# Recurrent part: one product of 128 columns in place of two of 64 for the decayed keys and the read vectors

## What was changed

The products of w0 with the decayed keys (banks g) and with the read vectors (banks r) have the same stationary operand. They become one product of 128 columns, whose moving operand is two stretches of 64 columns at a distance in the same memory: first the read vectors (in `SM`), then the keys (in `TL`). It runs at the place of the old g product. The two banks r are gone, the VectorE eviction of r (addition of the read vectors, into `RT3`) moves from step `ry` into step `gh`, between the evictions of g, and step `ry` keeps only the y0 products on TensorE and nothing on VectorE.

```diff
--- before.py
+++ after.py
@@ -282,8 +282,8 @@
 RW_BANKS = {
     "gate": (("zw", "act"), ("za", "act")), "ss": (("ss", "dve"),), "bo": (("bo", "dve"),), "bv": (("bv", "act"),),
     "am": (("am", 0, "act"), ("am", 1, "act")), "wz": (("wz", 0, "act"), ("wz", 1, "act")),
-    "gh": (("g", 0, "dve"), ("g", 1, "dve"), ("h", 0, "dve"), ("h", 1, "dve")),
-    "ry": (("r", 0, "dve"), ("r", 1, "dve"), ("y0", 0, "act"), ("y0", 1, "act")),
+    "gh": (("gr", 0, "dve"), ("gr", 1, "dve"), ("h", 0, "dve"), ("h", 1, "dve")),
+    "ry": (("y0", 0, "act"), ("y0", 1, "act")),
     "y": (("y", "dve"),), "cen": (("cen", "act"),), "var": (("var", "act"),), "zg": (("zg", "dve"),),
     "zgate": (("zzw", "dve"), ("zza", "dve"), ("zzg", "act")), "zsquare": (("zss", "dve"),), "zbo": (("zbo", "dve"),),
     "ztl": (("ztl", "act"),), "zsm": (("zsm", "dve"), ("zam", "dve")), "za2": (("za2", "act"), ("zbv", "act")),
@@ -1115,14 +1115,21 @@
                             last = mm(b[s, P * n:P * n + P], x[s, 4 * q + n, :], flat(kb[s, 4 * q + n, :, :]), True, True)
                     last.then_inc(filled, 1)
 
+            def reads_and_keys(i, m, h, k):
+
+                reads = SETS[i % 2] + 4 * C * (4 * h + k) + C
+                keys = SETS[i % 2] + 2048 + 3 * P * k + P + D * h
+                row = arena[BOTH[m], reads:reads + C]
+                return bass.AP(row.tensor, row.offset, [row.ap[0], [keys - reads, 2], [1, C]])
+
             def gh(i):
                 w, t = WZ[i % 2], TL[i % 2]
                 emptied(pe, ("wz", i, 1))
-                bs = [open_bank(pe, ("g", i, m)) for m in range(2)]
+                bs = [open_bank(pe, ("gr", i, m)) for m in range(2)]
                 for k in range(4):
                     for h in range(2):
                         for m in range(2):
-                            last = mm(bs[m][BOTH[h], D * k:D * k + D], w[BOTH[m], 4 * h + k, 0:D], t[BOTH[m], k, 1, D * h:D * h + D],
+                            last = mm(bs[m][BOTH[h], P * k:P * k + P], w[BOTH[m], 4 * h + k, 0:D], reads_and_keys(i, m, h, k),
                                       True, True)
                             if (k, h) == (3, 1):
                                 last.then_inc(filled, 1)
@@ -1141,14 +1148,6 @@
 
             def ry(i):
                 w, t, sm = WZ[i % 2], TL[i % 2], SM[i % 2]
-                bs = [open_bank(pe, ("r", i, m)) for m in range(2)]
-                for k in range(4):
-                    for h in range(2):
-                        for m in range(2):
-                            last = mm(bs[m][BOTH[h], C * k:C * k + C], w[BOTH[m], 4 * h + k, 0:D], sm[BOTH[m], 4 * h + k, 1, :],
-                                      True, True)
-                            if (k, h) == (3, 1):
-                                last.then_inc(filled, 1)
                 bs = [open_bank(pe, ("y0", i, m)) for m in range(2)]
                 for k in range(4):
                     for h in range(2):
@@ -1164,7 +1163,7 @@
 
             def ch(i, n):
                 if n == 0:
-                    emptied(pe, ("g", i, 1))
+                    emptied(pe, ("gr", i, 1))
                 if n == 0 and i % 2 == 0:
                     pe.wait_ge(st0_ready, i // 2 + 1)
                 else:
@@ -1175,7 +1174,7 @@
                 last.then_inc(filled, 1)
 
             def y(i):
-                emptied(pe, ("r", i, 1))
+                emptied(pe, ("gr", i, 1))
                 emptied(pe, ("ch", i, 6))
                 b = open_bank(pe, ("y", i))
                 for n in range(8):
@@ -1627,7 +1626,7 @@
                     link(dve.tensor_tensor(GA, KM, E2, ALU.mult))
                 if n == 1:
                     if i >= 2:
-                        emptied(dve, ("r", i - 2, 1))
+                        emptied(dve, ("gr", i - 2, 1))
                     dve.scalar_tensor_tensor(BE, THA, 1.0, KK, ALU.add, ALU.mult)
                     link(dve.tensor_tensor(v3(KRB[:, 1 + i % 2, :]), v3(RS), e1, ALU.mult))
                 if n == 2:
@@ -1664,9 +1663,11 @@
 
             def gh(i):
                 c, g = divmod(i, 2)
+                r0 = KRB[:, 1 + i % 2, :].rearrange("p (k t) -> p k t", t=P)
                 for m in range(2):
-                    b = wait_job(dve, ("g", i, m))
-                    dve.tensor_tensor(GS3[:, m:8:2], b[:, 0:256].rearrange("p (a b) -> p a b", b=D), bc(EYE2, 4),
+                    b = wait_job(dve, ("gr", i, m)).rearrange("p (k x) -> p k x", x=2 * C)
+                    dve.tensor_tensor(GS3[:, m:8:2], b[:, :, C:2 * C], bc(EYE2, 4), ALU.add)
+                    dve.tensor_tensor(RT3[:, :, C * m:C * m + C], b[:, :, 0:C], r0[:, :, C * m:C * m + C],
                                       ALU.add).then_inc(freed["dve"], 1)
                 if i:
                     emptied(dve, ("ch", i - 1, 7))
@@ -1676,13 +1677,6 @@
                                       bcl(DCC[:, c, 8 * g + m:8 * g + 8:2], D), ALU.mult).then_inc(freed["dve"], 1)
                 if g == 0:
                     dve.memset(ST[:, 0, :], 0.0).then_inc(st0_ready, 1)
-
-            def ry(i):
-                for m in range(2):
-                    b = wait_job(dve, ("r", i, m))
-                    r0 = KRB[:, 1 + i % 2, :].rearrange("p (k t) -> p k t", t=P)
-                    dve.tensor_tensor(RT3[:, :, C * m:C * m + C], b[:, 0:4 * C].rearrange("p (k t) -> p k t", t=C),
-                                      r0[:, :, C * m:C * m + C], ALU.add).then_inc(freed["dve"], 1)
 
             def ch(i, n):
                 c, g = divmod(i, 2)
@@ -1829,7 +1823,7 @@
                 dve.scalar_tensor_tensor(MXL[0][:, :, T:TOK], ZFO, XS, MXH[0][:, :, T:TOK], ALU.mult, ALU.subtract).then_inc(z_done, 1)
 
             steps = {"derive": derive, "place": place, "lshift": lshift, "ltanh": ltanh, "shift": shift, "ss": ss, "scan": scan, "km": km, "bon": bon, "fin": fin, "sm": score_products, "xi": xi,
-                     "lx": level_update, "gh": gh, "ry": ry, "ch": ch, "y": y, "fo": fo, "mxl": mxl, "zshift": zshift, "zgate": zgate,
+                     "lx": level_update, "gh": gh, "ch": ch, "y": y, "fo": fo, "mxl": mxl, "zshift": zshift, "zgate": zgate,
                      "zscan": zscan, "zsquare": zsquare, "zkm": zkm, "zbo": zbo, "zfin": zfin, "zsm": zsm, "zx": zx, "zws": zws, "zy": zy, "zst": zst,
                      "zfo": zfo, "zmxl": zmxl}
             def step(kind, *at):
```

## The program it belongs to

```python
def step(S, inp):
    r_t, w_t, k_t, v_t, kk_t, a_t = inp
    sa = jnp.einsum('bhij,bhj->bhi', S, -kk_t)
    S = (S * w_t[:, :, None, :] + sa[..., None] * (kk_t * a_t)[:, :, None, :]
         + v_t[..., None] * k_t[:, :, None, :])
    return S, jnp.einsum('bhij,bhj->bhi', S, r_t)
S_fin, y = lax.scan(step, wkv0.astype(jnp.float32), xs)
```

## Where the time went without the edit

| | before |
|---|---|
| time, median of 3 runs | 1617.14 us (1615.13 to 1619.14) |
| profiled execution: the run's time, and the span of its trace | 1617.14 us, 1617.1 us |
| TensorE matmul busy (PE) | 1525.0 us, 94% |
| TensorE weight load busy (PEld) | 1192.5 us, 74% |
| VectorE busy (DVE) | 1142.3 us, 71% |
| ScalarE busy (ACT) | 730.3 us, 45% |
| chain that ended last | PE 83%, DVE 11%, issue 3%, ACT 3% |
| mean granted TensorE clock | 0.979 |

### One profiled run, no edit

One profiled execution on the slowest core, in us unless ns is written; L12 is line 12 of the kernel. 1 busy time (PEld: TensorE's weight loads), 2 busy tenths in 40 slices (PEclk: granted clock), 3 DMA queues, 4 the chain that ended last, 5 costly groups with the idle time before them and its releaser, 6 DMA issues.

```text
span 1617.1 us, 41521 instructions
## 1 busy us (share of the span) xinstructions
PE 1525.0 (94%) x17667; PEld 1192.5 (74%) x17667; DVE 1142.3 (71%) x2453; ACT 730.3 (45%) x1286; POOL 269.9 (17%) x188
## 2 busy tenths in 40 slices
PE   6999999998998898889779999999999999999998
PEld 4586666665677676667558966888888888888887
DVE  3699999987877767787532889988888886000056
ACT  4743223114688646676552235555555554311200
POOL 2433221003221211122223100000000002322100
PEclk9999999998999799999989999999999999999999
DMA  8223112225530202120223201111222223721001
GB/s 301 64 79 132 53 57 83 92 92 184 172 93 21 74 23 61 37 64 8 69 96 106 103 33 53 53 53 64 94 80 80 93 80 120 301 76 53 27 30 79
DMA packets 53938, 138.84 MB, mean 86 GB/s; under 512 B 17658, under 2 KB 24570, under 8 KB 46426
## 3 DMA queue, kind: packets, MB, share of 16 engines
q1 hardware_dynamic: 52666, 135.13, 24.3%
q0 software_dynamic: 1088, 1.05, 0.2%
HBM read 106.44 MB, written 29.72 MB: 84 GB/s over the span
## 4 chain that ended last, share of the span: by engine, by line
PE 83%; DVE 11%; issue 3%; ACT 3%; DMA 0%; SPq 0%; DVEq 0%; ACTq 0%
PE bank L2633 79%; PE bank L2800 2%; DVE arena L2294 1%; PE bank L1092 1%; DVE arena L3016 1%; PE bank L1037 1%; DVE arena L2328 1%; DMA arena<-oht 0%; DVE arena L1611 0%; PE bank L1997 0%; DVE arena L1663 0%; DVE arena L1714 0%; DVE arena L2306 0%; DVE arena L3144 0%; DVE arena L1711 0%
## 5 line engine op out<-in xcount | busy, mean ns | idle before, releaser
L2633 PE MATMUL bank<-arena 64*64 64x64 f32 (+11 forms) x16960 | 1444.3, 277 | 76.4 <-issue 19.7
L2633 PEld LDWEIGHTS bank<-arena 128*128 128x128 f16 (+7 forms) x16960 | 1117.2, 120 | 400.4 <-issue 118.5
L3056 DVE TENSOR_SCALAR_CACHE_REDUCE arena<-arena 128x384 bf16<-128x384 f32 (+6 forms) x231 | 196.9, 917 | 1.2
L3187 POOL TENSOR_TENSOR arena<-arena 128x2048 f16<-128x2048 f32 x32 | 130.3, 4075 | 400.1 <-ACT arena L2843 388.0
L2842 ACT ACTIVATE arena<-arena 128x2048 f16<-128x2048 f32 x32 | 61.0, 1905 | 160.4 <-PE bank L2633 135.1
L2859 ACT ACTIVATE arena<-bank 128x352 f32<-128x352 f32 x72 | 33.1, 463 | 184.3 <-PE bank L2633 184.3
L1844 POOL TENSOR_TENSOR arena<-arena 128x512 f32<-128x512 f32 x40 | 54.7, 1376 | 233.7 <-PE bank L2633 106.7
L2488 POOL COPY arena<-arena 128x2 f32<-128x2 f32 x22 | 22.4, 1020 | 426.5 <-DVE arena L2428 326.6
L2459 DVE COPY arena<-bank 128x256 f32<-128x256 f32 x4 | 1.7, 425 | 121.5 <-PE bank L2633 121.5
L2151 ACT ACTIVATE arena<-arena 128x1024 f16<-128x1024 f32 x76 | 65.9, 937 | 35.8 <-DVEq L2319 35.8
L2206 ACT ACTIVATE arena<-bank 128x264 f32<-128x264 f32 x114 | 43.5, 390 | 78.9 <-PE bank L2633 78.9
(11 more groups left out here) (290 smaller groups left out, 1429.9 us busy)
## 6 DMA issues: line engine op xcount, KB each, us to landing
arena<-slabs SPq DMA_DIRECT2D x53, 1024.0 KB, 4.8
arena<-kcache SPq DMA_DIRECT2D x32, 256.0 KB, 4.3
arena<-vcache SPq DMA_DIRECT2D x32, 256.0 KB, 5.2
prw<-arena SPq DMA_DIRECT2D x42, 176.0 KB, 1.9
hd<-arena SPq DMA_DIRECT2D x11, 528.0 KB, 2.7
arena<-xt SPq DMA_DIRECT2D x8, 528.0 KB, 11.4
x1d<-arena SPq DMA_DIRECT2D x8, 512.0 KB, 2.6
arena<-x1d SPq DMA_DIRECT2D x1, 4096.0 KB, 19.4
```

The costliest lines, as they stand in the source:

```text
L2633: return nc.tensor.matmul(out, lhsT, rhs, start=start, stop=stop, skip_group_check=True)
L3056: last = dve.tensor_scalar(junk, a, s, None, op, ALU.add, accum_out=cnt[:, k:k + 1])
L3187: pool.tensor_tensor(WL[r].rearrange("p a b -> p (a b)"), STG[s], WH[r].rearrange("p a b -> p (a b)"), ALU.subtract).then_inc(slab_lo, 1)
```

## Forecast, written ahead of the run

TensorE's stream, in turn with a VectorE run, was taken to set the pace. Savings of 0.2 to 1.2 us over 8 items were judged unmeasurable: 1616.4 us, between 1612.5 and 1621.0, mostly run scatter.

## Measured

New time over old: 0.9938, so faster.

The kernel after takes 1606.63 us (median of 5 runs, 1606.19 to 1611.08) and the kernel before 1615.48 us (5 runs, 1614.49 to 1619.14). The ratio is 0.9938, with a 95% interval of 0.9920 to 0.9956: faster by 0.62%, some 9 us, where no change was forecast. The profiled execution after took 1611.08 us, with a span of 1609.4 us, so the two traces lie 7.7 us apart.

A forecast was written before the change was run, and what follows sets the result against it.

The forecast's parts named there:

- TensorE streams through the two steps without a gap: In steps gh and ry TensorE has no gaps, later waiting 0.93 us for VectorE, so its stream length counts.
- nothing else is a term above 1 us: Moved evictions, work shifted between gh and ry, and two banks fewer per item: no term above 1 us in all.
- The products: Merged g and r products: 1.09 us per item becomes 1.06; saving 0.03 to 0.15 us, 0.2 to 1.2 over 8 items.
- The strongest way to the other side: Merged records overlap no better than wz's, 60 ns each: 6.6 us more, 1623.8 us; slower was given 0.10.
- The moved evictions: VectorE's two read evictions, 0.75 us together, move into gh, fit its 1.57 us idle; the next chain product loses nothing.
- Work between gh and ry moves without moving the end: On TensorE gh grows by 0.5 us and ry shrinks equally; ScalarE's work moves between them, the end stays.

## Afterwards

### Why the prediction was wrong

**The main cause.** The kernel became 9 us faster because TensorE's instruction blocks came in time, not because its products became shorter. TensorE's instructions come over a transfer queue in blocks of 16384 bytes, one for every 256 of them by the counts of the trace (36052 and 141). In the recurrent part from about 575 to 825 us ("the stage" below), TensorE stood still for 10.8 us before without anything to wait for in the program, in breaks of up to 2.7 us inside runs of equal products, and went on 1.2 to 1.6 us after a block had landed; after the change it was 0.9 us, and the stage went from 249.75 to 239.67 us. The change takes 64 instructions out of each item, and with that moves every later block boundary. With the same products issued as two of 64 columns, and banks and evictions as after, 10.9 us of such stalls were back and the kernel took 1620.2 us. With a whole block of 256 instructions added ahead of the stage the kernel after still took 1610.5 us, and with half a block 1619.4 us, beside 1618.0 us of the kernel before. So the gain is luck: it comes from where the block boundaries happen to fall in the kernel after, and not from what the change was made for. The kernel before was tried at two such positions and had the stalls at both (10.8 and 8.7 us); whether another one would free it too was not tried.

**The step that failed.** The prediction said that TensorE streams through the two steps without a gap, so that only the length of its stream counts, and that nothing else is a term above 1 us. The gap-free stretch it had been read from was one period of eight. The intervals between the last operations of step fin of successive items in the kernel before, 33.76, 35.44, 32.03, 33.07 and 32.45 us, show that others were longer by up to 3.4 us; after the change they are 30.82, 32.65, 32.05, 32.05 and 32.06 us. The profile of before had it too: 10.8 us of TensorE's idle time in this stage were put down to issue, and the prediction never asked what that was.

**The products: right.** It said that 64 records of 64 columns (1.09 us by the mean of a run) become 32 of 128 (1.06 us), with a saving of 0.03 to 0.15 us per item. By the starts of the records it was 0.93 us before (14.6 ns each) and 0.88 us after (27.3 ns each), 0.06 us per item or 0.5 us in all. In an undisturbed period even this is not seen: 32.03 us before, 32.04 us after.

**The strongest way to the other side: it did not come.** Records of 128 columns at 60 ns each, as where only two quarters of the array take turns, would have cost 6.6 us. They came every 27 ns, nearly twice the 14.6 ns of those of 64 columns: with four quarters in turn the columns are paid for, and the order of the loops kept that.

**The moved evictions: right that they cost nothing, and they give nothing.** VectorE had stood idle for 1.57 us before the two evictions of the read vectors; after the change it did them without a gap between those of the transition matrices. With them moved, the banks merged and only the products left as two of 64 columns, no gain remained.

**Work between gh and ry moves without moving the end: roughly right.** In a period without stalls the run that holds gh grew from 5.86 to 5.99 us and that with ry shrank from 2.23 to 1.80 us. What had not been seen is that TensorE, now less held up, waits longer for ScalarE's evictions of the transposes, 8.3 against 3.7 us. Of 9.9 us of stalls removed this took 4.6 back, and waits for VectorE's level updates took 1.2 (5.9 to 7.1 us), while waits for VectorE's chain operation (6.9 to 4.5 us) and for the end of fin (5.1 to 3.4 us) became shorter; all idle time of TensorE in the stage fell by 8.9 us.

**Why a block comes late.** The trace shows when a block starts and lands, not when it was asked for, so this part is inference. Two observations bear on it. Three of the breaks in the kernel before (2.26, 2.72 and 1.86 us) stand at a block that starts as a burst of data ends, 442 to 477 instructions after the one before. With the loads of the first two bursts cut to 16 columns in place of 512 or 1024, both breaks were gone, issue fell from 10.8 to 7.3 us and the kernel took 1614.1 instead of 1617.1 us; the clock was higher too, 0.99 against 0.96 in the stage, so the 3 us are not all the bursts'. The others stand in dense runs without a burst: there TensorE takes 264 instructions, over a block's worth, in 2.23 us, while successive blocks start at least 3.3 us apart. Even behind the late blocks of the first two breaks the next one started only 3.61 and 3.64 us later, although TensorE took just 61 and 32 instructions in between. By these figures the stock built up in slower steps must carry a dense run through, and it matters how full that is when the run or a burst begins; the traces do not show the stock itself. Which part each of the two has in the kernel before was not separated further.

The Trainium skill, in "Runtime: NRT & Kernel Launch", section "Instruction fetch mechanics", says that instructions are refilled in blocks of 16 KiB, 256 instructions. By that rule, the trace agrees: 16384 bytes a packet, and 36052 instructions over 141 packets. The same section calls the cost of crossing a boundary mostly hidden. For most blocks of this kernel that holds (in the stage before, 47 blocks started and TensorE broke off at 9), but not for those above, where the measured breaks of 1.4 to 2.7 us decide. "DMA: Bandwidth & Descriptors", section "Queues, rings and completion order", in the Trainium skill, says that a DMA engine takes turns between its queues a whole packet at a time; the vanished breaks without the bursts fit a block that waits its turn, but no run here shows the queueing itself.

### What to carry to other kernels

When a profile puts idle time down to issue in the middle of a run of equal instructions, set it beside the transfers of the instruction queue: if the engine resumes shortly after a block lands, the count of instructions and the position of the blocks are a term of the sum. In such a kernel an edit of a few instructions can move the time by 0.6% for reasons that have nothing to do with its purpose, and the next edit can undo it. Test a small gain by adding half a block and a whole block of harmless instructions ahead of the stage before the gain is put down to the edit, and read a period from several of its repetitions, not one.

### What was not expected of the hardware

- TensorE can run dry: in dense runs of products with 64 by 64 weights it takes 264 instructions in 2.23 us, the blocks of 256 started 3.3 us apart at best, and it went on only 1.2 to 1.6 us after a late block had landed, 57 times out of 57 in eight traces.
- Padding products of 4 columns, 32 rows high and all into the same columns of the same bank, followed each other every 0.21 us, against 14.6 ns for records of products of 64 columns spread over the four quarters of the array: 13.3 us from the first to the last of 64 records. Why was not looked into.
